# Normalising the rows of a two-layer decoder trunk before the dense products instead of after them

## What was changed

A new step `on` stands ahead of `f1` and ahead of `pl`. In it PE finishes the sum of squares, ACT makes the factor 1/rms (`Ln`, then `Exp`), and DVE writes the eight tiles of `hnD` with the weight and the factor in one instruction each. The eviction of `f2` is then one addition to h from PSUM. In `pl` ACT takes tanh straight from PSUM into the buffer that the gate uses. The order of the lanes on all five engines is made anew (the strings are left out here).

```diff
 def dense(b, L):
-    out += [(("oj", b, L, c), 2.1 * f, (("o", L, c // 4),)) for c in range(8)]
+    out += [(("oj", b, L, c), 2.1 * f, (("o", L, c // 4),)) for c in range(8)] + [(("on", b, L, "f"), 2.0 * f, ())]
...
+    out += [(("on", b, L, "p"), 2.0 * f, ())]
...
 # PE
+            def on(b, L, tag):
+                for c in ((6, 7) if tag == "f" else (7,)):
+                    yield
+                    yield from ssqD((b, L, tag), c, sizes(b)[3])
...
 # ACT
-                act.activation(rsD[:, 0:n], rsD[:, 0:n], AF.Exp, scale=-1.0 if tag == "f" else -0.5).then_inc(*A.up())
+                act.activation(rsD[:, 0:n], rsD[:, 0:n], AF.Exp, scale=-0.5).then_inc(*A.up())
...
-                if hf_ == 0 and j == 2:
-                    yield
-                    rstd(b, L, "f")
...
-                if c == 0:
-                    rstd(b, L, "p")
-                yield
-                act.wait_ge(*at("tp", b, L, c))
-                t = tD[slot("tD", "p", b, L, c)][:, 0:n]
-                act.activation(t, t, AF.Tanh, scale=0.5).then_inc(*A.up())
+                act.wait_ge(*at("pg", b, L, c))
+                t = buffer(tdr, tD, "p", b, L, c)[:, 0:n]
+                act.activation(t, bankD("pg", b, L, c)[:, 0:n], AF.Tanh, scale=0.5).then_inc(*A.up())
+                mark(A, "free", "D", "pg", b, L, c)
...
+                elif kind == "on":
+                    rstd(*a)
...
 # DVE
-            def normed(b, L, tag, c):
-                n = sizes(b)[3]
-                own()
-                dve.tensor_scalar(hnD[:, c, 0:n], h[b % 2][:, c, 0:n], pv("nff%d" % L if tag == "f" else "nple%d" % L, c), None, ALU.mult).then_inc(*V.up())
-                mark(V, "hnD", b, L, tag, c)
+            def on(b, L, tag):
+                n = sizes(b)[3]
+                dve.wait_ge(*at("rsD", b, L, tag))
+                for c in range(8):
+                    dve.scalar_tensor_tensor(hnD[:, c, 0:n], h[b % 2][:, c, 0:n], pv("nff%d" % L if tag == "f" else "nple%d" % L, c), rsD[:, 0:n], ALU.mult, ALU.mult).then_inc(*V.up())
+                    mark(V, "hnD", b, L, tag, c)
...
-                t = take_t("f2", b, L, hf_, c)[:, 0:n]
                 dve.wait_ge(*at("f2", b, L, hf_, c))
-                tt(t, bankD("f2", b, L, hf_, c)[:, 0:n], rsD[:, 0:n], ALU.mult)
+                tt(hc, hc, bankD("f2", b, L, hf_, c)[:, 0:n], ALU.add)
                 mark(V, "free", "D", "f2", b, L, hf_, c)
-                ott(hc, hc, t, ALU.add)
-                mark(V, "free", "tD", "f2", b, L, hf_, c)
                 if hf_ == 1:
                     mark(V, "h", b, L, "p", c)
-                    normed(b, L, "p", c)
...
-            def pl(b, L, c):
...
-                tt(t, bankD("pg", b, L, c)[:, 0:n], rsD[:, 0:n], ALU.mult)
```

More of the change, by code:

```diff
@@ L64 @@
     "pe":
[L65 to L72, removed]
@@ L73 @@
-        "D6MD2M14D7M173D",
-    "act":
[L75 to L81, removed]
@@ L82 @@
-    "dve":
[L83 to L90, removed]
@@ new lines @@
+        "100f5H210e42b14c68M16Q6M3Q33M5Q2D3Q22D5M2D3M2DMDM10D3M5QMD4M3QDM9D10M17D12M5Q6MD11M3Q2D3M2D12MD2M5Q3MD3Q8M4D3M4D14M3D6M5QD3Q30D5QD3Q26D2M5QD5Q5DM3DM2D"
+        "MDMDM2DMDM10D2M3DM3DM2D3M5D7M14D4M5D7M5D3M2DM17DM5D6M5D4M5DM3DM12D2M11D16M4D8M6D3M3D2M8D6M2D2MD2M10D3MDMD2M2D2M2D2M9DM2D2M5D2M12D3M5D2M15DM3D2M2DM3D2M"
+        "D2M2DM5D2M2DM9D7MDMD7MD5MD7MDMD7MD3M3D8M4D2M4D2M4D3M18D2M2D4M4DM2D10M4D3M2D6M4D3M2D4M3D2M2D3M2D2M14D6M19D3M9D9M20DM2D3M42D7M2D3MDM2D7M2D3MDM3DM7D6M3D4"
+        "M17DM2DM3D5M2D3MD3M3D10M5D4MD2M3D5M16D6MD4M3D4M2D2M2D2M2D2M7DMDM4DM3D2M14D3M2D2M16DM2D2M2DM4D2M2DM2DMD3M6DM3D3M2DM2D5MD2M2D7MD9MD4M4D7M7D9M5DM3DM9DM5D"
@@ new lines @@
+        "M2D2M8DM3DMD2M2DM3DMD4M2D3M3D7M11D3MD4MD2MD6M9D3MD2M17D6M3D3MD2MD5M3D3M6D3M8D4M3DM2D2M10D4M5D7M3D3MDM4DM20D6M2D4M2DM2D3M2DMD2MD3MD4MD3MD6MD6MD2MD2MDMD"
+        "5M12D5M12D6M3D3M2DM3D3MD2M3D2M3D2M2DM3D3M8DM4DM4D3MD2M7D3MDM20D2M5D3M2D11M2DM5D2MDM3D3MD4M4D4MD4MD2M3D4MD3MD3M20D8MD2M2D7MD2M4D7MD4M2DMD2M2D2MD2MD3M3D"
+        "2M2D3M3D5M3DM3DM4D2MDM4D5M8D4MD3M2DM3DM4D8M5DM8D4M3D5M3D7MDM9D5M2DM2DM7D3M4D2M2D2M4D2MD7M8D4M6DMD2M5D4M13D6M4DM5D4M7DM18D6M3D4M5DMDM3D2MD3MD3MD3M2D4M2"
+        "D2M2DM5D3MD4M8D2M2DM3DM3D6M2D2M4D3M2D2M9D6M3D4M22D3M7DM3D3M3D2M9D2M3DM2D4M3D4M4DM8D5M2DM3D7M4DM6D2MDM12DM4D6M2D4M4DM3D3MD3M2D4MD8MD2M6D6M2D2MDM3DM9D2M"
@@ new lines @@
+        "6D7M2DMDM3D4M3D4M2DM3D4M3D5M13D3MD4MDM13D6M2DM186D",
+    "act":
+        "100f210e5H14c42b3MQ2MQ4M2QM3Q2MQ7M2Q15M6Q3MQMQ4MQ2MQ6M2Q3MQ6M2QMQ11M2QM3Q6M4QMQ16M4Q3MQ8DMD2MD4M5D3M4QD7MQ3MD3M2DM7D17M4Q9MQ19M4QMQ6M12DM4D11M3D6M4QDQ"
+        "8D5Q7DM4QD3QM2D2M2D2MD2M3DM4D6MDMDMD5MD2MD2M2DM2D8MDM2D2M2DM6D6M13D2M5D2M6D3M2D14MD3MDMD2M2DMDMD9MDMD4MD3MD2M2DM2DM4D2MD2M2DMD4M2D3MD3M3DMD2MDM2D3M2DM"
+        "2D3M5D20M10DM2D8M2DM12D12M2D10M2D4M2D6MD3MDMDM4D3MD5M8D2M2D7M3DMDM6D6M2D2M2DM2DM2DM8D12M9D4M4D2M10D2MD2M3D8MD5MD7MDMD2M2D2MD8MD4MD3MD2MD2M2DMDM4D2M2D3"
+        "M2D3MDMDMD5M3D3M2DM2D3M2DM2D3M5D19M11DMDMDM2D6M3DM3DM8D11MDM2D6MD5M2D2MD4MD3M2DM3D2M3DM2DM3D15M3D2MD3M2D5MD2MDMDMDMD8MDMD2M2DM5D4M5D2MD4M9D3M2D2M2D3MD"
+        "3MD2MD4MD3MD4M2DMD2MDM2D4M2D6M2D8MD2MD2MDMDMD3M2D4MD6MD3M3D3MD3M3DM3D4M4D4MD3M2D4M2DMD4M3D5M5DM3D11M11D6MD3M5D11M2DM3D3M2D8MD2MD4MDMD4M4DMD5MD3MDM4D2M"
+        "4D4M2D4M3D2MD2MD5M2DMD7MD2MDMDMDMD8MDMD2M2DM10D4M4D4M13D2M4D3MD2MD3MD2M2D3M2D7MDMDMD3MD3MD2MDMDM2D9MDM2DMDM4D2M4DMD2MDMDM3D3MD9MD2M2DM4D9MD2MDM7D6M9D2"
+        "M4D2M3D3MD2M2D5MD3MD4M3D6MD5M3D5MDMD4M2DMD3M2DM6D2M4D6M81D",
@@ new lines @@
+    "dve":
+        "Q100f210e5H14c42b4Q11M3Q4MQ15M8Q3MQ14M2Q13MQ6MQMQ7MQ2MQ5MQMQ6M2Q19M3D3Q15D14M2DM2D4M2D3M3Q4M2D2M2DM6D10MD16MD14M3Q5M4D8MD7MD3Q7M4D4M4D16M4D3Q9D3Q6D5Q1"
+        "4D13M10D7MD5M2D4M2D2M2DM2D3M2D7M2D2M4D2MD2M7D4M4D2M8D3M6D19M2D7M2D2MD3MD2MD12M7D11M9D3M6D2M4D2MD4M2D2M2D3M2DM2D3M6D3M2D4M2D7MDMD11M2D5MD5MD8M4D7M2D2M2"
+        "D2M4D2M4D3M2D6M2D12M2D8M2D8MD7M3DM7D13M18D7M2D2M2D3M2DM2D3M10D5MD4MD4MD2M2D4MD2M2D2M8D4M4D2M4D2MD6MD6MD10MD5M2D6MDM2D12M5D11M7DM2DM2DM6D2M2D2MD4M2D2M2"
+        "D2M2D2M2D3M6D3M2D7MD3MD2MD3MD5MD2MD6MD5M3D8M2D6M6DM2D3M2DM2D2M2D2MDMDMD2MD2MDMD9MD5M2D10MD5M3D4MD2M2DMD13M13D7M2D2M2D4MD7M2D5M2D8M2D2M2DM2DM2D2M6D2MD2"
+        "M2D2M3D2M2D6M4D11M2D10M2D5M2D5M4D6M2DM2D12M4D10MD6M2D2MD2M2DMD3M2DMD2M3DM4DM2D2M4DM2DM2D12MD6M2D10M2DM2DM2D6M2D6M2D3M2D4M2D6M3D12M3D9M2D7M4D9M2D2M2D2M"
+        "2D2M4D5M2D10M2D5MD4MD3MD2MD8M2D7MD18M2D5MD4M2DM5D13M7D7M2D2M2D3M2DM2D5M2D3MD4M2D7M4D3M6D2M2D2M7D4M3D2M4D2M6D6M2D6M2D4M2D8MD3M2D3MD7M2D4MD2MDMD12M22D9M"
+        "5D13M2D5M4D3M2D10M2DM2D2M2D2M2D3M2D2M4D5M2D3M6D2M2D6M2D6M2D8M2D2M2D5MD4MD8M2D12MDMD6M2D12MD7M2D2MD4MD3M2D5M81D",
@@ L91 @@
     "sp":
-        "11MH3c3b3c10Qc4Qc2Q11fQ66M6Q3fQ3f9QbQb2fb2fb5Q4f3b2f5Q3b5Q3b5Q4b7Q24ebc6e5Hc9f69Mc6f3M2e6f8e15f8e20M4ec2ec35Mc6f2e3f4e3f6e4f6b4f4b2f2b2f3b4f5b24ebf81M"
-        "3ef3e203Df5H6e3f8e4f20M2f2e35M2e4f6e2f8e2f4e2f8e4f10e2f6e2f6e4f14ef81M2ef2e135Df2D5H2e3f8e6f20M4e39M4e4f8e2f6e2f2e4M2f2e6M2e16M6e4f4e2M2e3M2eM2e2M4e2M"
-        "2eM2e2f2e2f29M4e4f6e3M2e3M2e2M2e3M4e137D5Hf23M2ef2ef8e3f12e4f20M2f2e36M6e4f6e2f8ef9M4e2f8e3f8e4f21M2f2e20M8e3M2e3M2e2M2e8M2e137D36e71D",
+        "11MH3c3b3c10Qc4Qc11f2Q66M7Q3fQ3f5Qb4Q2fbQb2fb4f4QbQb2fb5Q4b5Q4b5Qb3c2b7Q24e5H10e9f69M6f3M2e6f8e15f10e20M4ec2ec35Mc6f2e3f4e3fb2f4b2f4b2fb2f3b2f2b2f3b2f"
@@ L95 @@
+        "b2fb24eb6e209D5H4ef81M10ef2ef6e3f6e4f20M2f2e35M2e4f4e2f8e2f6e2f10e4f10e2f2e2f6e4f6e141D5H2e77Mf4M2e2f6e3f8e4f20M2f2e4M2e35M2e4f8e2f4e4M2f4e2f4e22M2e4f"
+        "4e2M2eM2e2M2eM2e2M2e2M2eM2e2f2e2f29M4e4f6e3M2e5M2e3M4e141D5Hf19M2e4M2e2f8e3f10e4f20M2f2e36M6e4f6e2f10ef9M2ef2ef6e3f8e4f20M2f2e21M8e2M2e3M2e3M2e8M4e141"
+        "D36e73D",
     "pool":
-        "3f3eD42b5H687M14c8Q8f8Q2f16Q2e3Q4e3Q2e3Q2e3Q2eQ2e4Q2e3Q2e2Q2e5Q4e3Q2e3Q4e4Q2e3Q2eQ2e9f4Q2f66D81f24e66D183e532D",
+        "3f3eD687M42b5H14c8Q8f8Q2f14Q2e2Q2eQ2e5Q2e2Q2eQ2e5Q2e3Q4e5Q2eQ2e2Q2e5Q4eQ2e4Q2e11f4Q4e6Q68D81f24e68D183e548D",
@@ L114, in lane_of @@
         return "e" if step[1] == "D" else "f"
+    if kind == "pc":
+        return "f"
     if kind == "wb":
@@ L120, in lane_of @@
         return "Q"
-    if kind in ("oj", "f1", "f2", "pl", "pl2", "nf", "pt"):
+    if kind in ("oj", "on", "f1", "f2", "pl", "pl2", "nf", "pt"):
         return "D"
@@ L792, in f1 @@
                 mark(P, "f1", b, L, hf, j)
-                if hf == 0 and j < 2:
-                    yield
-                    yield from ssqD((b, L, "f"), 6 + j, n)
             def f2(b, L, hf, c):
@@ L826, in pl @@
                 if c == 0:
-                    yield
-                    yield from ssqD((b, L, "p"), 7, n)
                     yield
@@ L911, in run @@
                     yield from oj(*a)
+                elif kind == "on":
+                    yield from on(*a)
                 elif kind == "f1":
@@ L939, in act_program @@
         def act_program(act):
-            sqd, sqm, rrr, khr, sar = Ring("sqD", 2), Ring("sqM", 2), Ring("rr", 2), Ring("kh", 2), Ring("sa", 2)
+            sqd, sqm, rrr, khr, sar, tdr = Ring("sqD", 2), Ring("sqM", 2), Ring("rr", 2), Ring("kh", 2), Ring("sa", 2), Ring("tD", 2)
```

(36 more changed lines are left out.)

## What the kernel has to compute

```python
def rmsnorm(x, g):
    xf = x.astype(jnp.float32)
    y = xf * lax.rsqrt(jnp.mean(xf * xf, axis=-1, keepdims=True) + EPS)
    return (y * g.astype(jnp.float32)).astype(x.dtype)
...
        h = h + out
        hn = rmsnorm(h, prm['norm_ff'][i])
        h = h + jnp.matmul(jnp.square(jax.nn.relu(jnp.matmul(hn, prm['w_ff1'][i]))), prm['w_ff2'][i])
        gate = jax.nn.sigmoid(jnp.matmul(rmsnorm(h, prm['norm_ple'][i]), prm['w_ple_gate'][i]))
        h = h + gate * jnp.matmul(p[i], prm['w_ple_proj'][i])
```

## Baseline

| | |
|---|---|
| time, median of 3 runs | 2424.36 us (2422.39 to 2515.08) |
| the profiled execution's own time | 2424.99 us |
| its span, slowest core | 2423.4 us |
| spans of the 8 cores | 2396.3 to 2423.4 us |
| TensorE (PE) busy | 1955.3 us, 81% |
| VectorE (DVE) busy | 1528.8 us, 63% |
| ScalarE (ACT) busy | 991.1 us, 41% |
| GpSimd (POOL) busy | 223.6 us, 9% |
| HBM traffic | 210 GB/s over the span |

### Its profile

The page is one execution under the profiler, slowest core; times in us unless marked ns, Lnnn a source line. Parts: engine busy times, 40 slices in busy tenths (PEclk is TensorE's granted clock), DMA queues, the critical chain, the costliest instruction groups (busy, mean ns, idle before and its releaser), DMA issues.

```text
span 2423.4 us, 38391 instructions; the slowest of 8 cores (2396.3 to 2423.4 us)
## 1 busy us (share of the span) xinstructions
PE 1955.3 (81%) x11356; PEld 1034.6 (43%) x11356; DVE 1528.8 (63%) x3139; ACT 991.1 (41%) x1767; POOL 223.6 (9%) x253
## 2 busy tenths in 40 slices
PE   2446668569888888798999879979997998998697
PEld 0223334335444444343455434434443454444354
DVE  5786876345476654556775664588767647566825
ACT  3323323153534245435353643534235634623433
POOL 2126434700000000000000000000000000000000
PEclk9767888889988998899899989989999999999899
DMA  9742857797939997673155366416655684455553
GB/s 184 201 120 91 201 152 180 177 252 247 267 102 212 222 250 199 252 241 133 63 194 184 119 242 216 153 67 212 215 209 173 214 267 167 154 205 177 199 206 125
DMA packets 131396, 451.07 MB, mean 186 GB/s; under 512 B 50432, under 2 KB 73216, under 8 KB 83584
## 3 DMA queue, kind: packets, MB, share of 16 engines
q1 hardware_dynamic: 118224, 385.72, 46.5%
q0 software_dynamic: 12976, 62.90, 16.0%
HBM read 417.63 MB, written 90.70 MB: 210 GB/s over the span
## 4 chain that ended last, share of the span: by engine, by line
PE 51%; DVE 18%; DMA 15%; issue 8%; ACT 5%; SPq 1%; POOL 1%; DVEq 1%; ACTq 0%; POOLq 0%
PE pd L542 21%; PE pd L806 12%; PE pm L609 6%; PE pm L542 5%; DMA wD<-wf 4%; DMA wM<-wb 3%; DMA wD<-wb 2%; DMA wb<-wD 2%; DVE FR L1575 2%; DVE hnM L1494 2%; DVE FR L1388 1%; PE pn L554 1%; DVE tD L1388 1%; DMA h<-xT 1%; DVE h L2031 1%
## 5 line engine op out<-in xcount | busy, mean ns | idle before, releaser
L542 PE MATMUL pd<-hnD,wD 128*128 128x384 bf16 (+1 forms) x3040 | 614.5, 356 | 46.3 <-DVE tD L2016 14.4
L806 PE MATMUL pd<-hid,wD 128*128 128x384 bf16 (+1 forms) x2560 | 519.2, 360 | 46.9 <-DMA wD<-wf 38.2
L542 PEld LDWEIGHTS pd<-hnD,wD 128*128 128x128 bf16 x3040 | 298.0, 100 | 321.1 <-issue 85.5
L806 PEld LDWEIGHTS pd<-hid,wD 128*128 128x128 bf16 x2560 | 255.0, 101 | 281.2 <-issue 81.6
L1249 ACT ACTIVATE rr<-pd 128x384 bf16<-128x384 f32 (+1 forms) x320 | 167.9, 530 | 268.5 <-PE pd L542 216.9
L542 PE MATMUL pm<-hnM,wM 128*128 128x384 bf16 (+1 forms) x1120 | 239.0, 369 | 39.7 <-DVE FR L1388 16.5
L1388 DVE TENSOR_TENSOR tD<-pd,rsD 128x384 f32<-128x384 f32 (+1 forms) x240 | 146.1, 611 | 196.7 <-PE pd L806 148.7
L609 PE MATMUL pm<-wM,hnM 128*128 128x512 bf16 x816 | 198.2, 394 | 25.6 <-DMA wM<-wf 11.8
L1232 ACT ACTIVATE sqD<-h 128x384 bf16<-128x384 f32 (+1 forms) x200 | 114.0, 572 | 251.4 <-DVE h L1392 128.1
L1388 DVE TENSOR_TENSOR hid<-rr 128x384 bf16<-128x384 bf16 (+1 forms) x160 | 67.4, 422 | 199.9 <-ACT rr L1249 199.7
L542 PEld LDWEIGHTS pm<-hnM,wM 128*128 128x128 bf16 x1120 | 113.1, 103 | 149.8 <-issue 66.5
(11 more groups left out here) (310 smaller groups left out, 2609.2 us busy)
## 6 DMA issues: line engine op xcount, KB each, us to landing
wD<-wb SPq DMA_DIRECT2D x160, 1024.0 KB, 6.0
wM<-wb SPq DMA_DIRECT2D x82, 1024.0 KB, 7.6
wD<-wf POOLq DMA_DIRECT2D x40, 1024.0 KB, 15.2
wb<-wD SPq DMA_DIRECT2D x40, 1024.0 KB, 12.4
wM<-wf POOLq DMA_DIRECT2D x13, 1024.0 KB, 17.7
wb<-wM SPq DMA_DIRECT2D x13, 1024.0 KB, 17.4
FR<-xT SPq DMA_DIRECT2D x6, 768.0 KB, 9.0
h<-xT SPq DMA_DIRECT2D x3, 1536.0 KB, 18.3
```

The lines of the kernel that those rows point to most:

```text
L542: mm = pe.matmul(ps[0:m, 0:n], w[:, k, o:o + m], src[:, k, so:so + n], start=(k == 0), stop=(k == nk - 1))
L806: mm = pe.matmul(ps[:, 0:n], w[:, k, :], hid[:, k, 0:n], start=(k == 0), stop=(k == 15))
```

## Timing with the edit

Run time went up by 2.6%.

The new kernel takes 2497.14 us (median of 4 runs, 2475.85 to 2698.77) against 2423.38 us (4 runs). The ratio is 1.0261, with a 95% interval from 1.0203 to 1.0319: about 63 us slower. The median is over all four runs, but the ratio leaves out the slow ones, such as the one of 2698.77 us, in which one die had a granted clock of 0.77. On a second chip, beside the experiments, the ratio was 1.0240 (1.0170 to 1.0310). In the profiled run cores 0 to 3 had a granted clock of 0.88 and cores 4 and 5 one of 0.91, as all had before, so windows and chains of after are read from core 5 (span 2471.2 us); the page is that of core 0. The spans of cores 4 and 5 grew from 2402.1 and 2416.6 us to 2454.9 and 2471.2 us, by 53 and 55 us, so some of the 63 us may be the lower clock of the slowest core.

What follows compares the result with a forecast made beforehand. It took PE as the first limit, with DVE's load delaying both lanes. From 2424 us, 12 for the last phase plus 36 for the other places minus 30 for DVE's relief gave 2442 us, range 2385 to 2495.

Steps and rivals of the forecast that it cites:

- What bounds: In the stretch from 1600 to 1900 us PE comes first, busy 268 of 300 us; DVE's load delays both lanes.
- The instructions: On DVE, 240 row-factor multiplications go, 146 us; 160 hnD writes cost 33 us more; DVE loses about 113 us.
- The relief, 30 us: Shorter queues on DVE give back an estimated 30 us over the nine mixed phases.
- The length of the wait, 8 us: On lane D's path: 3.3 us to the factor, eight hnD writes 4.6 us, about 8 us at 20 places.
- The last phase, 12 us: With no lane M there, f1 pays all of 8 us and pl some 4 us: 12 us.
- 2 us open at each of 18 places, 36 us: Outside the last phase, lane M fills most of each gap; 2 us of each is left open, 36 us.
- The other side: Lane M fills all 18 gaps and a third or more of DVE's 113 us comes back: about 2386 us.

## Looking back

### Why the prediction was right in direction and too small in size

Forecast were 2442 us in a range from 2385 to 2495, and "within 2%" as the likeliest outcome (0.57). The 2423.38 us of the kernel before times the measured ratio, 1.0261, is 2487 us: slower as forecast, inside the range, but by 63 us in place of 18, and so over the 2% that had a chance of 0.29.

The main cause of the measured 63 us (1.026) is the wait for the row factor, directly and through the new order of the lanes that is to fill it: which piece of the dense part (lane D) or of another block's mixer (lane M) comes next on each engine. With the short evictions, but with nothing waiting for the factor and each tile written behind its eviction (the factor left out), the old order of the lanes took 0.9893 of before. The wait, with the eight writes behind it, at only 12 of the 20 places then took it to 1.0203. In the new order the same 12 waits gave 1.0132, so the order pays there; but it costs 1.7% by itself, and leaves 1.3 us a place in place of 6.3.

**The sum that the runs give.** The relief of DVE gives back 1.1%, 26 us (0.9893). The new order of the lanes takes 42 us (from 0.9893 to 1.0066, the same instructions). The wait with its burst of eight writes takes 42 us in that order (from 1.0066 to 1.0240, the second measurement of the new kernel). Together +58 us on that chip, against 63 on the first. These terms are differences of ratios, in part from different chips, and the intervals leave each open by 10 to 20 us. The lengths of lane D's ways, from the last weight load of the product ahead to the second group behind, bear them out. In the sum of the twenty places the wait makes them 83 us longer in the old order with 12 waits, 21 us in the new order with the same 12, and some 50 us in the new order with all 20; the kernel lost 75, 16 and 42 us.

**What bounds.** I had said that PE comes first and that DVE's load delays both lanes. PE's busy time doesn't show the first: on core 5, at the same clock, it rose by 29 us without more work, so the share said little. The second is shown in the old order, by the 26 us. In the new kernel it isn't shown: putting 98 us of multiplications back on DVE left it at 1.0227 for 1.0240, and the intervals leave 20 us open.

**The instructions.** I forecast 146 us of multiplications gone and 33 us more for the writes, 113 us in all; DVE's busy time fell by 121 us, and the write took 707 ns for the 713 that I took from a like instruction. Right.

**The relief, 30 us.** It was a guess of how much of 113 us comes back as time. In the old order, with nothing waiting for the factor, 26 us were measured; that counts also the waits for the factor at the evictions, which went. That the size came out is luck, and whether the relief brings as much in the new kernel isn't shown.

**The length of the wait, 8 us.** The first write started 3.2 us after the product and the next group 8.1 us after it, for the 3.3 and 8 us of the forecast. With the wait put into the old order at 12 places the ways grew by 7 us a place. Right.

**The last phase, 12 us.** The forecast was 8 us ahead of `f1` and 4 us ahead of `pl`. The two ways there grew from 2.1 to 8.7 us and from 3.1 to 8.6 us, by 6.6 and 5.5 us, 12 us together. The sum was right, its split was not.

**The step that failed: 2 us open at each of 18 places, 36 us.** These are the waits ahead of `f1` and `pl` in the nine phases that run both lanes. I had lane M fill most of each wait at no price. Taken in the new order, the waits cost 42 us, of which 12 are the last phase's, and so 30 us or 1.7 us a place are left open, near what I had said, within the 20 us that the noise leaves. But the work that fills them has to be kept for them, and that term was missing from the sum. With the factor not waited for at all, the new order was still 42 us slower than the old one: on one core PE waited 51 us for the mixer's normalised tiles in place of 35, and 49 us for its gated outputs in place of 31, and in the median of the cores it idled 37 us more in all. So the 18 places cost 30 + 42 = 72 us, twice my 36. Why the new order pays just this much, and whether another one would pay less, no run shows; a search for a better order wasn't made.

**The other side.** The way to 2386 us was that lane M fills all gaps for nothing and "a third or more" of DVE's 113 us comes back. A third is 38 us and gives 2398 us; 2386 us needs 50 us of the 113, and 26 us were measured. And the filling wasn't for nothing.

**The clock.** In the old order, in which nothing fills the wait, PE idled 3.0 and then 3.8 us at one place, and 2.0 and then 3.9 us at another. The granted clock over three ways with the wait was 0.75, 0.74 and 0.82, for 1.00 at the same places without it. The two levels are 1.2 and 2.4 GHz, so matmuls behind the gap ran partly at the lower one: at the second place 16 matmuls of lane M took 5.06 us with the wait ahead of them and 3.61 us without it. In the new kernel the clock was 0.89 and 0.93 at the two places where lane M's matmuls stand in the gap, and 0.85 in the last phase; at the first of these it was 0.90 in the new order without any wait too. The Trainium skill, "TensorE: Matmul & The Clock Gate", Part 1, says that the throttled state is the default and that activity releases it; the trace agrees, as the clock fell only where PE had idled in these ways. At the second place the way grew by 7.5 us, of which 5.6 us are more idle time and 1.5 us the longer time of those 16 matmuls. For the other places clock and idle time weren't separated.

### What to carry to other kernels

A factor that belongs to a row can be applied after a product, and its reduction then runs beside the product; applied ahead, the whole reduction and every write that depends on it stand between two products. Price such a move by the length of the serial way (here 8 us) times the places, as an upper estimate, before counting the instructions that it saves: 121 us less on DVE lost against 20 waits. Where another stream of work is to fill a wait, count what it costs to keep that work back too, and test it by taking the wait out while the new order stays: here it was as large as the wait that remained. And a cheaper eviction can be worth having by itself: with the deferred factor's multiplications and their waits merely left out it brought 1.1% in the old order. Moving them to an idle engine could hardly bring more there; that wasn't tried.

### What the runs showed that I had not expected

- The same instructions on the same data took 0.9893 and 1.0066 of before in two orders of the lanes, 42 us apart. PE's idle time up to the last weight load of the gate was 435 and 472 us (medians of the cores).
- 98 us of multiplications put on DVE in the new kernel cost nothing that could be measured (1.0227 against 1.0240, with 20 us open), while taking 146 us of them out of the old order brought 26 us.
- At the same 12 places a wait cost 6.3 us in the old order, where nothing fills it, and 1.3 us in the new one. The ways with the wait were about equally long in both orders (13.0 and 15.8 us at one place, 13.2 and 13.9 us at another). The difference lies in the ways without it: 3.1 and 5.7 us in the old order, and 17.1 and 8.9 us in the new, with lane M's matmuls already in them.
